# S5 recurrence: the D*u term as diagonal matmuls, turning tables by sine, merged elementwise operations

### What is the reference?

```python
def s5_mixer(u, x0_re, x0_im, lam_re, lam_im, log_step, b_re, b_im, c_re, c_im, d, w_glu, b_glu):
    lam_bar = jnp.exp(lam * dt[:, None])                       # complex, 64 groups x 64 states
    bu = jnp.einsum('nlgh,gph->lngp', ug, b_bar)
    bu = bu.at[0].add(lam_bar[None] * x0)
    _, xs = lax.associative_scan(_lin_combine, (a, bu), axis=0)
    y = jnp.einsum('lngp,ghp->nlgh', xs, c).real.reshape(n, l, S5_WIDTH)
    y = y + d.astype(f32) * uf
    y = jax.nn.gelu(y)
    y = y * jax.nn.sigmoid(y @ w_glu.astype(f32) + b_glu.astype(f32))
    return y, jnp.real(xs[-1]), jnp.imag(xs[-1])
```

### What does the change do?

- The cosine and sine tables are no longer built by repeated complex doubling on VectorE. VectorE forms the angles in turns (a multiple of the step count, cut to a fraction of a turn by adding and subtracting a large number), and ScalarE takes sines of them. A small input cnt (1 to 64) is loaded for it.
- D*u goes into the same PSUM group as y: two more matmuls per group, with diagonal bf16 matrices of D's high and low part, that ScalarE builds. The gelu reads PSUM, VectorE's sum and its buffers are gone. The groups use two PSUM banks in turn, where they used three.
- The turns before and after the scans take real and imaginary part in one operation where they can: six operations of 1024 columns become two of 2048 and two of 1024.
- The carry between scans is held as a pair, scaled by the decay already (tables cR and sR), and rotated by three operations instead of six and a scaling.
- The state update of the sampled sequences is stacked in the same way. The decay table Rt is filled per pass (512 columns) and no longer once (2048 columns).

The diff's core (removed lines of the vector part are cut, as they stand above):

```diff
         E8c = sb("E8c", [128, 32, TC])
         E8s = sb("E8s", [128, 32, TC])
-        Rt = sb("Rt", [128, 32, TC])
-        L8 = sb("L8", [128, 5, 32])
-        R8, C8, S8, L8r, L8i = [L8[:, i, :] for i in range(5)]
+        s5i_t = sb("s5i_t", [128, 16, 2, 32])
+        Rt = sb("Rt", [128, 8, TC])
+        cnt_t = sb("cnt_t", [128, TC])
+        L8 = sb("L8", [128, 9, 32])
+        R8, cR, L8r = [L8[:, i, :] for i in range(3)]
+        sP, sR, L8i = [L8[:, i:i + 2, :] for i in (3, 5, 7)]
         Xb = sb("Xb", [128, 2, 8, 144], BF16)
-        ysb = [sb("ysb%d" % i, [128, 432]) for i in range(2)]
-        rt2 = sb("rt2", [128, 2, 8, TC])
-        carry = sb("carry", [128, 2, 8])
-        ctm = sb("ctm", [128, 2, 8])
+        cy, cz, cx = [sb(x, [128, 2, 8]) for x in ("cy", "cz", "cx")]
         s5pf = sb("s5pf", [128, 2, 32])
-        s5i_t = at(gam_base, "s5i_t", [128, 16, 2, 32])
-        rt1 = at(gam_base + 4096, "rt1", [128, 2, 8, TC])
+        dlo = sb("dlo", [128, 8])
+        dhi = sb("dhi", [128, 8], BF16)
+        diag = sb("diag", [128, 8, 2, 128], BF16)
+        rt = at(gam_base, "rt", [128, 2, 2, 8, TC])
         wzp = at(mix_base, "wzp", [128, 2, 2, 8, TC])
...
-                sp.wait_ge(n1["hb"], NT)
+                sp.wait_ge(s_u, NU)
+                sp.wait_ge(s_Cop, 8)
+                sp.dma_start(out=cnt_t[:], in_=cnt).then_inc(s_cnt, 16)
                 sp.dma_start(out=s5i_t[:], in_=s5i).then_inc(s_s5i, 16)
...
                     if cp == 0:
                         pe.wait_ge(s_kev, 8)
+                        pe.wait_ge(s_diag, 16)
                     for x in range(2):
                         ct = cp * 2 + x
                         for b, (t0, t1) in enumerate(TS):
                             n = ct * 3 + b
-                            if n >= 3:
-                                pe.wait_ge(s_yd, n - 2)
+                            yp = ps[4 + n % 2]
+                            if n >= 2:
+                                pe.wait_ge(s_gl, n - 1)
+                            for h in range(2):
+                                pe.matmul(yp[:, 0:(t1 - t0) * 144], diag[:, ct, h, :], uT[:, ct, t0:t1, 128:272],
+                                          start=(h == 0), stop=False, skip_group_check=True)
                             for lag in range(t1):
                                 lo = max(lag, t0)
-                                pe.matmul(ps[4 + b][:, (lo - t0) * 144:(t1 - t0) * 144], Kop[:, ct, lag, :],
-                                          uT[:, ct, lo - lag:t1 - lag, 128:272], start=(lag == 0), stop=False,
+                                pe.matmul(yp[:, (lo - t0) * 144:(t1 - t0) * 144], Kop[:, ct, lag, :],
+                                          uT[:, ct, lo - lag:t1 - lag, 128:272], start=False, stop=False,
                                           skip_group_check=True)
                             for i in range(t0, t1):
...
-                            a.activation(out=wz[:, :, :, x * 4 + q, :],
+                            a.activation(out=wz[:, :, :, x * 4 + q, :].rearrange("p b r t -> p r b t"),
...
-                            a.wait_ge(s_yd, n + 1)
+                            a.wait_ge(s_y, n + 1)
                             a.activation(out=yS[:, ct, t0:t1, :].rearrange("p t c -> p (t c)"),
-                                         in_=ysb[n % 2][:, 0:(t1 - t0) * 144], func=AF.Gelu_apprx_tanh).then_inc(s_gl, 1)
+                                         in_=ps[4 + n % 2][:, 0:(t1 - t0) * 144], func=AF.Gelu_apprx_tanh).then_inc(s_gl, 1)
...
+                for i, (j0, j1) in enumerate(ES):
+                    a.wait_ge(s_frac, i + 1)
+                    f, g = E8s[:, j0:j1, :], E8c[:, j0:j1, :]
+                    a.activation(out=g, in_=f, func=AF.Abs).then_inc(s_abs, 1)
+                    a.activation(out=f, in_=f, func=AF.Sin, scale=2 * math.pi).then_inc(s_abs, 1)
+                    a.wait_ge(s_abs, 2 * i + 2)
+                    a.activation(out=g, in_=g, func=AF.Sin, scale=-2 * math.pi, bias=small[:, 13:14]).then_inc(s_E, 1)
+                a.wait_ge(s_dlo, 2)
+                for ct in range(8):
+                    a.activation(out=diag[:, ct, 0, :], in_=ident_f[:], func=AF.Copy, scale=dsm_t[:, ct:ct + 1]).then_inc(s_diag, 1)
+                    a.activation(out=diag[:, ct, 1, :], in_=ident_f[:], func=AF.Copy, scale=dlo[:, ct:ct + 1]).then_inc(s_diag, 1)
...
+                MAGIC = 1.5 * 2.0 ** 23
+
+                def turns(out, tmp, x):
+                    v.wait_ge(s_z, z.n)
+                    z.on(v.tensor_scalar(out=tmp, in0=x, scalar1=MAGIC, scalar2=None, op0=ALU.add))
+                    v.wait_ge(s_z, z.n)
+                    return v.scalar_tensor_tensor(out=out, in0=tmp, scalar=MAGIC, in1=x, op0=ALU.subtract, op1=ALU.subtract)
+
+                z.on(v.memset(small[:, 13:14], math.pi / 2))
+                v.wait_ge(s_z, z.n)
+                z.on(v.tensor_scalar(out=T0, in0=TH, scalar1=8 / (2 * math.pi), scalar2=None, op0=ALU.mult))
+                z.on(turns(T1, T2, T0))
+                v.wait_ge(s_cnt, 16)
+                ang = rt[:].rearrange("p a b j t -> p (a b j) t")
+                tt(ang, T1.unsqueeze(2).broadcast_to([128, 32, TC]), cnt_t[:].unsqueeze(1).broadcast_to([128, 32, TC]), ALU.mult)
+                for j0, j1 in ES:
+                    turns(E8s[:, j0:j1, :], E8c[:, j0:j1, :], ang[:, j0:j1, :]).then_inc(s_frac, 1)
+                v.tensor_copy(out=dhi[:], in_=dsm_t[:]).then_inc(s_dlo, 1)
+                v.wait_ge(s_dlo, 1)
+                v.tensor_tensor(out=dlo[:], in0=dsm_t[:], in1=dhi[:], op=ALU.subtract).then_inc(s_dlo, 1)
                 tt(T0, EA, EA, ALU.mult)
                 tt(T1, T0, T0, ALU.mult)
                 tt(R8, T1, T1, ALU.mult)
...
+                for i in range(2):
+                    J = slice(*ES[i])
+                    v.wait_ge(s_E, i + 1)
                     v.wait_ge(s_z, z.n)
...
+                    z.on(v.tensor_scalar(out=sP[:, 0, J], in0=E8s[:, J, TC - 1], scalar1=-1.0, scalar2=None, op0=ALU.mult))
+                    z.on(v.tensor_copy(out=sP[:, 1, J], in_=E8s[:, J, TC - 1]))
+                    z.on(v.tensor_tensor(out=L8i[:, 1, J], in0=E8s[:, J, 0], in1=R8[:, J], op=ALU.mult))
+                    z.on(v.tensor_tensor(out=L8r[:, J], in0=E8c[:, J, 0], in1=R8[:, J], op=ALU.mult))
+                    z.on(v.tensor_tensor(out=cR[:, J], in0=E8c[:, J, TC - 1], in1=R8[:, J], op=ALU.mult))
                     v.wait_ge(s_z, z.n)
...
+                    z.on(v.tensor_tensor(out=sR[:, :, J], in0=sP[:, :, J],
+                                         in1=R8[:, J].unsqueeze(1).broadcast_to([128, 2, J.stop - J.start]), op=ALU.mult))
+                    z.on(v.tensor_scalar(out=L8i[:, 0, J], in0=L8i[:, 1, J], scalar1=-1.0, scalar2=None, op0=ALU.mult))
                 v.wait_ge(s_s5i, 16)
 
+                def table(x, cp, n):
+                    J = slice(cp * 8, cp * 8 + 8)
+                    x = x[:, J, :].rearrange("p j t -> p (j t)")
+                    for _ in range(n):
+                        x = x.unsqueeze(1)
+                    return x.broadcast_to([128] + [2] * n + [8 * TC])
+
+                def flat(wz):
+                    return wz[:].rearrange("p b r j t -> p b r (j t)")
+
                 def turn_in(cp, wz):
+                    w, r = flat(wz), flat(rt)
+                    tt(r, w[:, :, ::-1], table(E8s, cp, 2), ALU.mult)
+                    tt(w, w, table(E8c, cp, 2), ALU.mult)
+                    tt(w[:, :, 0], w[:, :, 0], r[:, :, 0], ALU.add)
+                    tt(w[:, :, 1], w[:, :, 1], r[:, :, 1], ALU.subtract)
+
+                def scan(wz, b):
+                    v.wait_ge(s_z, z.n)
+                    for i in range(2):
+                        x = flat(wz)[:, b, i]
+                        z.on(v.tensor_tensor_scan(out=x, data0=Rt[:].rearrange("p j t -> p (j t)"), data1=x, initial=0.0,
+                                                  op0=ALU.mult, op1=ALU.add))
+
+                def rotated(out, cp, wz, b, c, s_, before=None):
                     J = slice(cp * 8, cp * 8 + 8)
...
+                    w = wz[:, b, :, :, TC - 1]
+                    tt(cy[:], w, c.unsqueeze(1).broadcast_to([128, 2, 8]), ALU.mult)
+                    tt(cz[:], w[:, ::-1], s_[:, :, J], ALU.mult)
                     v.wait_ge(s_z, z.n)
...
+                    if before:
+                        v.wait_ge(*before)
+                    return v.tensor_tensor(out=out, in0=cy[:], in1=cz[:], op=ALU.add)
 
                 for cp in range(4):
                     J = slice(cp * 8, cp * 8 + 8)
+                    put(Rt[:], R8[:, J].unsqueeze(2).broadcast_to([128, 8, TC]))
+                    v.wait_ge(s_z, z.n)
+                    z.on(v.memset(Rt[:, :, 0:1], 0.0))
                     v.wait_ge(s_sev, evicted(cp, 0, 1))
                     turn_in(cp, wzp)
...
+                    scan(wzp, 0)
```

(71 more changed lines are left out.)

### What did one profiled run look like?

The page is one execution under the profiler, slowest core; times in us unless marked ns, Lnnn a source line. Parts: engine busy times, 40 slices in busy tenths (PEclk is TensorE's granted clock), DMA queues, the critical chain, the costliest instruction groups (busy, mean ns, idle before and its releaser), DMA issues.

```text
span 2147.7 us, 32589 instructions; the slowest of 8 cores (2127.3 to 2147.7 us)
## 1 busy us (share of the span) xinstructions
PE 1834.3 (85%) x11901; PEld 1011.0 (47%) x12000; DVE 887.6 (41%) x1706; ACT 449.0 (21%) x1063; POOL 274.4 (13%) x267
## 2 busy tenths in 40 slices
PE   1789333167999998979999999999999999999997
PEld 1456222133444444434455555555455545545653
DVE  6488888852545454432534112211311231131127
ACT  3454321121434343320320000000000000000014
POOL 3002000000212121110100210121012002101100
PEclk9899555589999999989999999999999999999999
DMA  9652002715747475445655895397287729828604
GB/s 214 154 166 96 1 1 35 120 37 160 112 100 112 100 112 122 82 130 134 60 89 49 119 114 82 51 146 99 20 118 101 96 38 144 113 20 113 64 10 168
DMA packets 307500, 204.23 MB, mean 95 GB/s; under 512 B 219152, under 2 KB 278416, under 8 KB 303632
## 3 DMA queue, kind: packets, MB, share of 16 engines
q0 software_dynamic: 258688, 104.87, 42.0%
q1 hardware_dynamic: 48656, 97.28, 14.5%
HBM read 279.16 MB, written 27.82 MB: 143 GB/s over the span
## 4 chain that ended last, share of the span: by engine, by line
PE 54%; issue 0%; ACT 0%; DVE 0%; DVEq 0%; ACTq 0%
PE ps L1346 32%; PE ps L1370 16%; PE ps L1323 6%; PE ps L238 0%; PE ps L1359 0%; DVE actT L1411 0%; ACT sil L1461 0%; ACT sqs L1468 0%; DVEq L1268 0%; ACT mixT L270 0%; ACT small L1475 0%; DVE small L1434 0%; DVE small L1437 0%; DVEq L1410 0%; ACTq L1460 0%
## 5 line engine op out<-in xcount | busy, mean ns | idle before, releaser
L1346 PE MATMUL ps<-mixT,wgu 128*128 128x384 bf16 x4224 | 689.0, 326 | 1.5 <-ACT mixT L270 1.3
L1346 PEld LDWEIGHTS ps<-mixT,wgu 128*128 128x128 bf16 x4224 | 413.1, 98 | 275.9 <-issue 1.8
L1370 PE MATMUL ps<-w,actT 128*128 128x512 bf16 x1551 | 340.1, 379 | 12.3 <-DVE actT L1411 10.9
L1411 DVE TENSOR_TENSOR actT<-sil,ps 128x384 bf16<-128x384 f32 x132 | 73.2, 555 | 598.1 <-ACT sil L1461 598.1
L1380 DVE TENSOR_TENSOR xn<-xn,ps 128x512 f32<-128x512 f32 x252 | 171.9, 687 | 260.9 <-PE ps L1370 177.0
L1461 ACT ACTIVATE sil<-ps 128x384 f32<-128x384 f32 x132 | 64.8, 491 | 908.2 <-PE ps L1346 908.2
L1370 PEld LDWEIGHTS ps<-w,actT 128*128 128x128 bf16 x1584 | 154.6, 98 | 197.3 <-issue 11.8
L1297 POOL DMA_DIRECT2D wgu<-w_f x88 | 101.2, 1155 | 596.7 <-PE ps L1346 533.0
L997 PE MATMUL ps<-wkv,hTp 128*128 128x512 bf16 x499 | 117.5, 389 | 27.1 <-DMA hTp<-hT_d 13.7
L352 PE MATMUL ps<-ring,wblk 128*128 128x384 bf16 (+1 forms) x768 | 126.3, 326 | 13.9 <-DMA wblk<-w_in 10.6
L393 PE MATMUL ps<-uT,Wop 32*128 32x144 bf16 (+1 forms) x1024 | 30.4, 302 | 123.0 <-ACT wzs L499 74.1
(11 more groups left out here) (208 smaller groups left out, 1576.2 us busy)
## 6 DMA issues: line engine op xcount, KB each, us to landing
wgu<-w_f POOLq DMA_DIRECT2D x88, 512.0 KB, 8.6
w<-w_f POOLq DMA_DIRECT2D x11, 2048.0 KB, 17.3
xa<-xs SPq DMA_DIRECT2D x17, 1024.0 KB, 8.9
hTp<-hT_d SPq DMA_DIRECT2D x32, 512.0 KB, 5.2
xn<-xs SPq DMA_DIRECT2D x9, 1024.0 KB, 7.7
y<-yo SPq DMA_DIRECT2D x18, 512.0 KB, 2.8
hT_d<-ring SPq DMA_DIRECT2D x17, 512.0 KB, 9.5
wqg<-w_in POOLq DMA_DIRECT2D x8, 1024.0 KB, 10.0
```

Source lines behind the costliest of these rows:

```text
L1346: ins = pe.matmul(ps[pb + x][:, 0:cn], wgu[fc % 3][:, k, x, :], h2T[:, k, c0:c0 + cn], start=(k == 0), stop=(k == 15))
L1370: ins = pe.matmul(ps[4 + cb][:], actT[k][:, ri * 128:(ri + 1) * 128], w2[:, k, cb * 512:(cb + 1) * 512], start=(k == 0), stop=(k == G - 1))
L1411: v.tensor_tensor(out=actT[fi][:, c0:c0 + cn], in0=sil[n % 2][:], in1=ps[(n % 2) * 2 + 1][:, 0:cn], op=ALU.mult).then_inc(s_act, 1)
```

### What were the times without the change?

| quantity | value |
|---|---|
| time, median of 3 runs | 2245.47 us (2146.85, 2245.47, 2305.69) |
| the profiled execution's own time | 2149.26 us |
| its span, slowest core (core 6) | 2147.7 us |
| spans of the 8 cores | 2127.3 to 2147.7 us |
| busy, whole span: TensorE / VectorE / ScalarE | 85% / 41% / 21% |
| 252 to 298 us (first pass): VectorE / TensorE / ScalarE busy | 40.04 / 4.00 / 2.83 us of 46 |
| 348 to 398 us (third pass): VectorE / TensorE / ScalarE busy | 43.66 / 16.12 / 9.43 us of 50 |
| granted TensorE clock in these two stretches | 0.50 and 0.60 |
| 489 us to the end: TensorE busy, granted clock | 1579.99 us of 1658.70, 0.99 |

### Faster or slower?

Change in run time: -1.4%.

| quantity | before | after |
|---|---|---|
| all runs, us | 2146.08, 2146.85, 2245.47, 2305.69 | 2117.44, 2121.09, 2162.2, 2386.69 |
| median of all, us | 2196.16 | 2141.64 |
| the profiled execution's own time, us | 2149.26 | 2117.44 |
| span of its slowest core, us | 2147.7 | 2115.8 |
| VectorE busy, whole span, us | 887.6 | 847.3 |

The kernel is faster by 1.4%: ratio 0.9863, 95% interval 0.9838 to 0.9889, about 29 us. The medians are not fit for this comparison, because two of the four runs of either kernel are slow ones (in the run of 2386.69 us the cores of one die had a granted clock of 0.83, those of the other 0.95), and the ratio is taken from the other two.

A forecast was written before the change was run, and what follows sets the result against it. VectorE's passes were taken to bound the S5 stage: 4.5 us a pass in four plus 12 us for D*u made 30 us, net 27 off 2147. It predicted 2121 us undisturbed, range 2106 to 2141.

The forecast's parts named there:

- What bounds the stage: In the S5 stage VectorE's passes set the time; TensorE waits 34.02 us for the last, so pass savings come off the end.
- D*u off VectorE, less the longer end: D*u sums leave VectorE's second to fourth pass, 12 us; diagonal matmuls lengthen last outputs 2 us, missing sum returns 0.6.
- paired carries: Carries in each VectorE pass go from about 7.5 us to 18 small operations, 5.0 us, saving 2.5 us.
- merged turns, scans, sampled states, Rt by pass: Per VectorE pass, three merged turns save 1.8 us together, sampled states about 0.7, filling Rt costs 0.5; scans stay unchanged.
- start of the first turn: VectorE's first turn in the S5 stage begins near 254 us, 2 us later than before.
- That the sine tables bring nothing: Before the passes, ScalarE's sines stand behind the K evictions, which end at 242.7 us, so dropping the doubling gains nothing.
- The way to the other side: In VectorE's four passes, reversed and doubly broadcast operands run at half rate, adding 53 us and ending at 2173 us.

### Why the prediction missed its range although its sum held

The kernel got faster by 1.4%, about 29 us, and the main cause is the length of VectorE's four passes in the S5 stage: the first three took 45.6, 50.4 and 49.2 us and take 41.3 us each. TensorE waits for the last pass before it can form the last outputs, so the end moved with them. The prediction was 2121 us, in a range of 2106 to 2141 us, and the median over all runs was 2141.64 us.

**The step that failed: what the range was drawn around.** The prediction took 27 us off the profiled execution of 2147 us and gave a range of 35 us around 2121 us. The profiled execution after took 2117.44 us, and the next run 2121.09 us. But the time of a kernel is the median of all its runs, these were 2117.44, 2121.09, 2162.2 and 2386.69 us, two of them 41 and 266 us above the forecast, and their median lies 0.6 us above the range. The times of the kernel before (2146.85, 2245.47 and 2305.69 us) had shown such a scatter to the upper side, and the range had no term for it. Where exactly the median fell is chance, as it is the mean of 2121.09 and 2162.2 us; that it fell above the sum is the scatter.

**What bounds the stage: right.** The forecast said that what VectorE saves in a pass comes off the end. With the D*u sums put back on VectorE alone the second pass grew from 41.4 to 45.8 us and the kernel took 0.9912 of the time before instead of 0.9863. With the old carries put back alone a pass grew from 41.3 to 43.6 us and the ratio was 0.9916.

**The sum: right in total, with its terms off in both directions.** From VectorE's last cast of u to the first matmul of the GLU the stage took 231.5 us and takes 204.4 us: 27.1 us less, where the sum said 27. The pitch of an operation is the time from its start to the start of the next.

| term | predicted, us | measured, us | from |
|---|---|---|---|
| D*u off VectorE, less the longer end | 12 - 1.4 | 9.5 | stage with the sums put back, 213.9 - 204.4 |
| paired carries | 10 | 9.4 | stage with the old carries, 213.8 - 204.4 |
| merged turns, scans, sampled states, Rt by pass | 8 | 8.5 | pitches: 4 x (3 x 0.53 + 4 x 0.21) + 3 x 0.33 - 3 x 0.74 |
| start of the first turn | -2 | -0.6 | from the last cast of u to it, 28.8 us before, 29.4 after |
| sum | 27 | 26.8, of 27.1 for the stage | |

The first two rows come from runs that undo the part alone; the third is read from pitches, and no run undoes it. In that row the sampled states and the filling of Rt count three times: the last pass updates the sampled states behind its last write of Xb, and the first filling of Rt lies ahead of the first turn, in the fourth row. The 0.3 us that the rows leave is within what single traces of different cores can tell. That the total agrees with the sum to 0.1 us is luck, as the errors cancel, between the rows and inside the third. The scans were forecast to stay as they are, but the pitch of a pair went from 2.65 or 2.66 us to 2.45 us, 16 pairs, about 3.3 us gained that the sum had put at nothing; the changed code no longer waits between the two scans of a pair. The three merged turns save 0.53 us each and not 0.6 (7.98 us before, 7.45 after), the sampled states 0.33 us a pass and not 0.7, and filling Rt costs 0.74 us a pass and not 0.5.

**That the sine tables bring nothing: right, and for the reason given.** VectorE was busy 23.6 us before the first pass and is busy 9.8 us, but ScalarE made the sines behind its 32 evictions of K (12.45 us), and VectorE waited 14.04 and 3.58 us for them. With the doubling put back the time was the same (ratio 0.9864 against 0.9863). With the sines moved ahead of the K evictions, and the diagonal matrices behind the first eviction of wzr, VectorE's first wait fell to 1.36 us, the stage lost 12.7 us more and the ratio was 0.9809 (0.9791 to 0.9827). So the gain was there and was held back by ScalarE's program order. The two moves were not run apart; the diagonal matrices last 4.7 us, so by an estimate about that much of the 12.7 us hangs on the second. The forecast had put the first turn 2 us later than before; counted from the last cast of u it came 0.6 us later (29.4 against 28.8 us).

**The way to the other side did not come about.** The prediction named half rate for reversed and doubly broadcast operands, at 53 us. Each multiplication of 2048 columns took 2.29 us with a reversed input and a table broadcast over two dimensions, and one of 1024 columns took 1.23 us before: 1,024 more columns cost 1.06 us. Plain additions of the kernel before, without such operands, show the same rate: 0.69 us for 512 columns and 1.23 us for 1024, so 0.54 us for 512 more. The Trainium skill, "VectorE: DVE Perf Modes", section "The TRN2 errata — SBUF-src ops pay a fixed extra latency per instruction", gives (N + 151)/0.96 ns for an fp32 add of two tensors, 2,291 ns for 2048 columns; the trace agrees, with 2.29 us for the reversed and broadcast multiplication too.

### What carries over to other kernels?

Where one engine's passes follow each other in program order, price every operation by its pitch, small ones as well: 14 fewer small operations a pass were worth as much here (9.4 us) as a whole elementwise step moved to another engine (9.5 us). Before work is handed to an idle engine, look at what stands ahead of it in that engine's own program, and at what it is put ahead of: the same sines were worth nothing behind 12.45 us of evictions, and 12.7 us ahead of them with the diagonal matrices out of the way of wzr. And where the runs before already scatter upward, a forecast of their median needs a term for that scatter beside the sum for the change.

### What did the runs show of the hardware that was not expected?

- Two scans of 512 columns that do not depend on each other, issued without a wait between them, take 2.34 us together where two with a wait took 2.55 us, 0.21 us less. The order of their buffer in memory changed as well, and no run separates the two.
- ScalarE ran Abs before it loaded the table for the sines and again after it, with no further load: one load of 1.28 us served for the five activations and the 16 copies behind it. The Trainium skill, "ScalarE: Activation LUTs", section "Table sets: the hidden batching unit", says that abs and copy are in every set; the trace agrees.
- The activation of 1536 columns took 1.47 us with no bias given and 1.57 us with the bias read per partition. By the Trainium skill, "ScalarE: Activation LUTs", section "What ACT_TABLE_LOAD costs", an estimate is 1.47 us with immediate scale and bias and 1.56 us with a bias per partition; the trace agrees to 0.01 us.
